# Mixture-of-experts layer: down products with the tokens stationary, an If on TensorE for the extra tokens, and an accumulating scatter of the gated rows

## The edit

1. **Down chunks.** The four chunks are now 512 rows by 512 columns of `w_down` each (`chunk_source`; `kh` is the half of the rows, `n` the half of the columns), read as 4 x 512 columns (`wide`). TensorE has the tokens' activations stationary (128 tokens) and 512 columns of weights moving, in three passes (high by high, low by high, high by low), into a bank `dn[n]` with the tokens on the partitions. The transposes of the result, the down bias in a block, and VectorE's sums of the down chunks are gone.
2. **An If on TensorE.** TensorE loads the block's number of tokens from a new table. Over 128, the gate and up chunks 1 to 7 have 160 tokens' width and every down chunk has a second set of three passes with the 32 extra tokens stationary; otherwise the width is 128 and there is no second set. Chunk 0 always has 160.
3. **Gates and scatter.** The token list carries the gate of each slot (7 columns instead of 2). ScalarE scales the finished rows by it (`y_take`), and GpSimd adds them to `acc_rows` in memory by two indirect DMAs with accumulation. `acc_rows` starts as `x2` plus the gated down biases, formed on TensorE and VectorE ahead of block 0. Slots without a token go to spare rows behind row 1024, also in `h_rows`.
4. **`sums`** takes a whole chunk (320 columns) in one instruction; `x_transposes` comes in two parts, all 128-row pieces of a part ahead of the 32-row ones; `xt` has two banks instead of three.
5. **`combine`** reads `acc_rows` once and normalizes.

```diff
 def chunk_source(w_gate_up, w_down, c_, e):
-        src = w_down[0, bass.ds(e, 1), :, (c_ - 2 * PAIR_CHUNKS) * CC:(c_ - 2 * PAIR_CHUNKS + 1) * CC]
+        kh, n = divmod(c_ - 2 * PAIR_CHUNKS, 2)
+        src = w_down[0, bass.ds(e, 1), kh * HALF:(kh + 1) * HALF, n * HALF:(n + 1) * HALF]
...
+                def scatter(buf, s):
+                    nc.gpsimd.indirect_dma_start(
+                        out=acc_rows, out_offset=bass.IndirectOffsetOnAxis(ap=idx_cur[0:SEG[s], s:s + 1], axis=0),
+                        in_=buf[:], in_offset=None, compute_op=ALU.add).then_inc(y_out, 16)
...
+                for t in range(TT):
+                    until(x2_ok, 2 * t + 2)
+                    pool.dma_start(acc_rows[t * P:(t + 1) * P, :], x2[:, t, :]).then_inc(acc_in, 16)
...
-                    until(yt_read, PC * b + PC)
-
-                    for s, n in enumerate(SEG):
-                        pool.dma_start(y_rows[bass.ds(row + s * P, n), :], y_st[s][:]).then_inc(y_out, 16)
+                    until(y_ok, 2 * b + 2)
+                    for s, buf in enumerate((y_main, y_ext)):
+                        scatter(buf, s)
                     if not last:
-                        head(b + 1)
+                        product(b + 1, 0)
                     until(y_out, 32 * b + 32)
                     pool.sem_inc(y_free, 1)
+                    if not last:
+                        take_list()
...
+                def y_take(b, n):
+                    act.wait_ge(mm_done, TILES * b + MM_AHEAD + MC * (GU + 2 + n) + MC)
+                    if n == 0:
+                        act.wait_ge(y_free, b + 1)
+                        act.wait_ge(cur_ok, b + 1)
+                    cols = slice(n * HALF, (n + 1) * HALF)
+                    nc.scalar.activation(y_ext[:, cols], mm[0:EXT, MC + n, :], ACT.Copy,
+                                         scale=gate_cur[0:EXT, 1:2]).then_inc(ext_read, 1)
+                    nc.scalar.activation(y_main[:, cols], dn[n][:], ACT.Copy, scale=gate_cur[:, 0:1]).then_inc(y_ok, 1)
...
                 def indices(turn):
                     dve.wait_ge(list_full, turn)
+                        dve.wait_ge(cur_ok, turn - 1)
...
+                def x_transposes(turn, groups):
+                    if groups[0] == 0:
+                        pe.wait_ge(rows_in, 32 * turn + 32)
+                    else:
+                        pe.wait_ge(x_lo_ok, XGS * turn + 1)
...
+                def chunk(b, c_, width):
+                    pe.wait_ge(lo_done, CHUNKS * b + c_ + 1)
+                    pe.wait_ge(sum_ok, GU * b + SUM_AHEAD + c_ - 1)
+                    if c_ == 1:
+                        pe.wait_ge(ext_read, 2 * b + EXT_AHEAD)
...
+                def down(b, c_, part, ext):
+                    kh, n = divmod(c_ - GU, 2)
+                    hi_, lo_ = wide(w_hi[c_ % SPLIT]), wide(w_lo[c_ % SPLIT])
+                    pe.wait_ge(a_lo_ok, PC * b + part[-1] // MC + 1)
+                    if part[0] == 4 * kh:
                         pe.wait_ge(lo_done, CHUNKS * b + c_ + 1)
+                    for ko in part:
+                        high, low = a_s[:, ko, 0, 0:P], a_s[:, ko, 1, 0:P]
+                        nc.tensor.matmul(dn[n][:], high, hi_[:, ko % 4, :], start=ko == 0, stop=False)
+                        nc.tensor.matmul(dn[n][:], low, hi_[:, ko % 4, :], start=False, stop=False)
+                        ins = nc.tensor.matmul(dn[n][:], high, lo_[:, ko % 4, :], start=False, stop=ko == KO - 1)
...
+                def block_products(b, last, width):
+                    ext = width > P
+                    for c_ in range(1, GU):
+                        chunk(b, c_, width)
                         if c_ == 2 and not last:
                             token_list(b + 2)
+                    early, late = range(4, 6), range(6, 8)
+                    down(b, GU, range(4), ext)
+                    if not last:
+                        x_transposes(b + 1, (0, 1))
+                    down(b, GU + 1, range(4), ext)
+                    if not last:
+                        x_transposes(b + 1, (2,))
+                    for part in (early, late):
+                        for c_ in (GU + 2, GU + 3):
+                            down(b, c_, part, ext)
...
                 def body(b, last):
+                    tokens = pe.value_load(k["block_tokens"][0:1, bass.ds(b, 1)], min_val=0, max_val=SLOTS)
+                    with pe.If(tokens > P):
+                        block_products(b, last, SLOTS)
+                    with pe.Else():
+                        block_products(b, last, P)
                     if not last:
-                        pe.wait_ge(x_lo_ok, len(XG) * b + 2 * len(XG))
-                        chunk(b + 1, 0)
-                    y_transposes(b, PC - 1)
+                        pe.wait_ge(x_lo_ok, XGS * b + 2 * XGS)
+                        chunk(b + 1, 0, SLOTS)
```

More of the change, by code:

```diff
@@ L95, in hybrid_moe_kernel @@
             route(nc, k, w_gate_up, w_down, b_gate_up, b_down, raw, raw_in)
-            experts(nc, k, w_gate_up, w_down, h_rows, y_rows, raw, raw_in)
-        combine(nc, k, g_final, y_rows, out_tiles)
+            experts(nc, k, w_gate_up, w_down, h_rows, acc_rows, raw, raw_in)
+        combine(nc, k, g_final, acc_rows, out_tiles)
 def three_passes(nc, out, still, moving, first, last):
@@ L1021, in experts @@
         a_s = sb("a_s", [P, KO, 2, SLOTS], F32R)
[L1022 removed]
+        half = [sb(f"half{i}", [P, MC, SLOTS]) for i in range(2)]
         gate = [sb(f"gate{i}", [P, MC, SLOTS]) for i in range(2)]
@@ L1230, in body @@
                                 a_high(b, j - 1)
-                        if c_ > 2 * PC + 1:
-                            y_rows_out(b, c_ - 2 * PC - 2)
-                        if c_ < CHUNKS or not last:
-                            halves(nb, nc_)
-                        if c_ == 2 * PC - 1:
-                            a_high(b, PC - 1)
-                        if c_ == 2 * PC + 1 and not last:
-                            x_high(b + 1)
-                    y_rows_out(b, PC - 1)
+                        if c_ < GU:
+                            halves(b, c_)
+                        if c_ == GU - 1:
+                            a_high(b, PC - 1)
+                        if not last:
+                            if c_ == GU:
+                                x_high(b + 1, 0)
+                                x_high(b + 1, 1)
+                            if c_ == GU + 1:
+                                x_high(b + 1, 2)
+                        if c_ == CHUNKS - 1:
+                            y_take(b, 0)
+                        if c_ == CHUNKS:
+                            if not last:
+                                halves(b + 1, 0)
+                            y_take(b, 1)
                 with act.Fori(0, final) as b:
@@ L1369, in x_transposes @@
[L1369 to L1375 removed]
+                    for t in range(TT):
+                        nc.tensor.matmul(lists[:, 0, 0:LIST_COLS], hot[:, t, 0:P], k["list_cols"][:, t, :],
+                                         start=t == 0, stop=t == TT - 1)
@@ L1409, in chunk @@
-                def chunk(b, c_, width=SLOTS):
-                    tiles(b, c_, range(KO), width)
-                def first_down_chunks(b, width):
-                    early, late, newest = range(KO - 2 * MC), range(KO - 2 * MC, KO - MC), range(KO - MC, KO)
-                    for c_, part in ((2 * PC, early), (2 * PC, late), (2 * PC + 1, range(KO - MC)),
-                                     (2 * PC, newest), (2 * PC + 1, newest)):
-                        pe.wait_ge(a_lo_ok, PC * b + part[-1] // MC + 1)
-                        tiles(b, c_, part, width)
@@ L1420, in _ @@
-                token_list(1)
-                x_transposes(0)
-                pe.wait_ge(mm_clear, 1)
-                pe.wait_ge(x_lo_ok, len(XG))
-                chunk(0, 0)
-                def chunks(b, last, width):
-                    for c_ in range(1, CHUNKS):
-                        if c_ == 2 * PC:
-                            first_down_chunks(b, width)
-                        elif c_ != 2 * PC + 1:
-                            chunk(b, c_, width)
+                            if s == 1:
+                                ins.then_inc(xt_full, 1)
@@ new lines, in _ @@
+                pe.wait_ge(mm_clear, 2)
+                token_list(1)
+                for n in range(2):
+                    for i in range(4):
+                        ins = nc.tensor.transpose(dn[n][0:E_, i * P:(i + 1) * P], k["gates"][:, 4 * n + i, :], k["ident"][:])
+                    ins.then_inc(gt_full, 1)
+                pe.wait_ge(gt_ok, 2)
+                for t in range(TT):
+                    for n in range(2):
+                        if t:
+                            pe.wait_ge(x2_ok, 2 * t + n - 1)
+                        nc.tensor.matmul(dn[n][:], gT[:, t * P:(t + 1) * P], k["bias_dn"][:, n * HALF:(n + 1) * HALF],
```

(12 more changed lines are left out.)

441 lines of the change are left out of this document (201 added, 240 removed).

## The computation

```python
logits = hf @ w_router + b_router                 # (1024, 32)
top_vals, top_idx = lax.top_k(logits, 4)
gates = jax.nn.softmax(top_vals, axis=-1)
# for each block of rows, all of one expert e:
gu   = xb @ w_gate_up[e] + b_gate_up[e]           # (rows, 2048)
gate = jnp.minimum(gu[:, :1024], 7.0)
up   = jnp.clip(gu[:, 1024:], -7.0, 7.0)
act  = gate * jax.nn.sigmoid(1.702 * gate) * (up + 1.0)
y    = act @ w_down[e] + b_down[e]                # (rows, 1024)
out  = segment_sum(y * row_gate[:, None], row_token, num_segments=1024)
x    = rms_norm(x + out, g_final)
```

## The kernel as it stood

| | |
|---|---|
| median of 3 runs | 2523.23 us (2523.14 to 2525.45) |
| the profiled execution: own time, span | 2527.22 us, 2525.5 us |
| PE matmul, weight load | 2337.2 us (93%), 2181.6 us (86%) |
| VectorE, ScalarE, GpSimd | 1820.3 us (72%), 1490.4 us (59%), 556.2 us (22%) |
| mean granted clock of TensorE | 0.925 of 2.4 GHz |
| TensorE: x16342 matmuls, of them in the expert chunks | 6144 pairs |
| memory read, written | 463.23 MB, 29.36 MB |

### Profiler output for the unedited kernel

How to read it: one execution, slowest core, us unless ns; L and a number is a source line. 1 busy time by engine, 2 the same in 40 slices (tenths; PEclk the granted TensorE clock), 3 DMA queues, 4 the chain that set the end, 5 groups by cost and what they waited for, 6 DMA issues and landing times. The chain is left out here.

```text
span 2525.5 us, 48860 instructions
## 1 busy us (share of the span) xinstructions
PE 2337.2 (93%) x16342; PEld 2181.6 (86%) x16342; DVE 1820.3 (72%) x2554; ACT 1490.4 (59%) x2229; POOL 556.2 (22%) x559
## 2 busy tenths in 40 slices
PE   7979999798699999999999999999999999999950
PEld 5767777687599999999999999999999999999950
DVE  4236766734687787888788788877777887777838
ACT  4133443411467777776777777676777776777622
POOL 0020211000222222232222223222222322222326
PEclk9978667698799999999999999999999999999975
DMA  3010000222687777788777777877777787777727
GB/s 129 9 35 17 17 0 0 73 105 78 217 258 243 250 251 245 254 261 257 234 253 252 247 253 255 262 238 251 250 251 245 253 263 245 243 252 256 256 74 278
DMA packets 439240, 493.13 MB, mean 195 GB/s; under 512 B 12385, under 2 KB 418401, under 8 KB 439169
## 3 DMA queue, kind: packets, MB, share of 16 engines
q1 hardware_dynamic: 422304, 433.90, 53.9%
q0 software_dynamic: 16896, 58.73, 6.2%
HBM read 463.23 MB, written 29.36 MB: 195 GB/s over the span
## 5 line engine op out<-in xcount | busy, mean ns | idle before, releaser
L1255 DVE TENSOR_TENSOR w_lo<-raw,w_hi 128x2048 fp32r<-128x2048 f32 x384 | 878.9, 2289 | 309.6 <-ACT w_hi L1170 278.5
L1402 PE MATMUL mm<-x_s,w_hi 128*128 128x320 f32 x4096 | 1068.5, 348 | 1.1 <-issue 1.1
L1404 PE MATMUL mm<-x_s,w_lo 128*128 128x160 f32 x4096 | 966.8, 236 | 0.0
L1404 PEld LDWEIGHTS mm<-x_s,w_lo 128*128 128x128 f32 x4096 | 784.5, 192 | 0.0
L1402 PEld LDWEIGHTS mm<-x_s,w_hi 128*128 128x128 f32 x4096 | 769.9, 188 | 2.6 <-issue 1.2
L1170 ACT ACTIVATE w_hi<-raw 128x2048 fp32r<-128x2048 f32 x384 | 732.1, 1907 | 7.5 <-PEq L860 7.1
L1402 PE MATMUL mm<-a_s,w_hi 128*128 128x320 f32 x2048 | 546.8, 351 | 0.0
L1404 PE MATMUL mm<-a_s,w_lo 128*128 128x160 f32 x2048 | 487.0, 238 | 0.0
L1404 PEld LDWEIGHTS mm<-a_s,w_lo 128*128 128x128 f32 x2048 | 397.3, 194 | 0.0
L1402 PEld LDWEIGHTS mm<-a_s,w_hi 128*128 128x128 f32 x2048 | 390.1, 191 | 0.9
L1127 POOL TENSOR_TENSOR sig<-gate,sig 128x320 f32<-128x320 f32 x128 | 244.0, 1906 | 433.3 <-ACT sig L1228 433.3
(11 more groups left out here) (211 smaller groups left out, 2879.7 us busy)
## 6 DMA issues: line engine op xcount, KB each, us to landing
raw<-in_w_gate_up SPq DMA_DIRECT2D x256, 1024.0 KB, 5.4
raw<-in_w_down SPq DMA_DIRECT2D x128, 1024.0 KB, 4.8
y_rows<-y_st POOLq DMA_DIRECT2D x32, 512.0 KB, 4.7
X<-in_x SPq DMA_DIRECT2D x8, 512.0 KB, 7.3
w_qk<-in_w_in SPq DMA_DIRECT2D x8, 512.0 KB, 4.7
w_raw<-in_w_out SPq DMA_DIRECT2D x8, 512.0 KB, 5.2
x<-in_x SPq DMA_DIRECT2D x8, 512.0 KB, 8.1
h_rows<-H SPq DMA_DIRECT2D x8, 512.0 KB, 2.6
```

Source lines behind the costliest of these rows:

```text
L1255: nc.vector.tensor_tensor(w_lo[c_ % SPLIT][:], raw[c_ % RAW][:], w_hi[c_ % SPLIT][:].bitcast(F32), ALU.subtract).then_inc(lo_done, 1)
L1402: nc.tensor.matmul(mm[t % BANKS][:, :, 0:width], hi_[:, ko, m * P:(m + 1) * P], in_s[:, ko, :, 0:width], start=ko == 0, stop=False)
L1404: ins = nc.tensor.matmul(mm[t % BANKS][:, 0, 0:width], lo_[:, ko, m * P:(m + 1) * P], in_s[:, ko, 0, 0:width], start=False, stop=ko == KO - 1)
```

## Expected

TensorE's instructions were taken to bound each block, 55.05 us. Blocks -88, ahead of block 0 +5 and tail -46 sum to -129, giving 2394 us against the median of 2523.2; range 2330 to 2465.

## Timing with the edit

The kernel now needs 2.8% less time.

| | |
|---|---|
| median of 4 runs | 2451.78 us (2450.0 to 2453.34) |
| the kernel before, on the same chip | 2523.24 us |
| ratio, 95% interval | 0.9715, 0.9698 to 0.9731 |
| forecast, range | 2394 us, 2330 to 2465 |
| the profiled execution: own time, span | 2451.07 us, 2449.4 us |

The change gained 71.5 us where 129 were forecast.

A forecast was written before the change was run, and what follows sets the result against it.

The forecast's parts named there:

- the free If: PE's sequencer ahead of chunk 1: load, register work and branches take 1.0 us, hidden by its lead; 0, uncovered up to 1.0.
- the first rival: VectorE and ScalarE set the narrow blocks: 50 us each, +58, 2452 us in all; chance 0.20.
- TensorE's own work: TensorE's instructions in each block, without waits: 43.6 us in a narrow block, 57.6 in a wide one.
- The copy's wait: Chunk 1 waits for ScalarE's second copy of `y_ext`, behind chunk 0's halves: 1.2 us in every block, bounds 0 and 1.6.
- x_low's wait: Second part of `x_transposes` waits for `x_low`, 8.3 us behind down's start: 1.3 us in narrow blocks, none in wide; bounds 0 and 2.
- VectorE's allowance: 0.5 us added to each narrow block because VectorE is nearly as busy as TensorE, making 46.6 us.
- My base of 1762: Time of all blocks in the kernel before: 32 blocks of 55.05 us make 1762 us.
- Ahead of block 0: Before chunk 0 of the first block: 16 float32 products of some 0.94 us each delay it, +5 us (0 to 14).
- Tail: From the last block to the end: combine falls from 75.8 to 26 us, last block ends 3.5 later; -46 (-40 to -50).
- the rival of the wide side: The If takes the wide side always, 32 blocks of 58.8 us: 2604 us; chance 0.02.
- the fourth: Scatter lands late (12 to 16 us), delaying GpSimd's product 1: up to 4 us a block, no change or little slower; chance 0.04.
- The jump's fetch: Each jump of PE's sequencer fetches code from memory: 5.0 us a block, +155, 2549 us; chance 0.05.

The follow-up runs named there:

- order_three: Changed kernel with chunk 11's hi and lo ahead of the last a_high and a_low, the extra tokens' copy first, and indices at the third step: 2363.27 us.
- ext_first: Changed kernel with ScalarE copying the second half of y (y_take) ahead of the two halves of chunk 0: 2415.1 us.
- idx_early: Changed kernel with VectorE's indices for the block after at the third step instead of the fourth: 2462.35 us.
- hi11_first: Changed kernel with a_high and a_low of the last product behind hi and lo of chunk 11, TensorE's order untouched: 2400.03 us.
- both: Changed kernel with TensorE's second x_transposes later and ScalarE's y_take copy ahead of the halves of chunk 0: 2391.68 us.
- gu_160: Changed kernel with all gate and up chunks 160 tokens wide, the If choosing only the down products: 2473.37 us.

## Looking back

### Why the prediction was right in sign and in the waits that it named, and 58 us off

The time lies in the range and the forecast named both new waits, the blocks' two lengths, the tail and the free If. But the range was wide, and the misses on TensorE's side went nearly all one way; nine of the 17 narrow blocks took more than the 50 us that the prediction gave as the sign of its being wrong, and their mean, 49.66, is just below it. The time came out at 2452, which is the first rival's total, but not by that rival's mechanism: VectorE is busy 39 to 41 of 50 us in narrow blocks, about as forecast, and in order_three, with 41.3 us, blocks take 45.5.

- **TensorE's own work.** Wide 58.02 against 57.6, narrow 44.62 against 43.6: of the 1.0 us, 112 pairs make 0.45 and 48 passes 0.2, the rest is in smaller parts. +17 us over the narrow blocks. The Trainium skill ("TensorE: Matmul & The Clock Gate", section "Back-to-back issue gap") gives N/2.4 + 2.5 ns as the isolated gap of N columns; the estimate worked out from it for the narrow pair was 0.216 us, and the trace disagrees with it by 8%. The rows' 0.230 was nearer.
- **The copy's wait:** 1.04 us in each block against 1.2. Right, and ext_first shows it to be real time.
- **x_low's wait:** a step that failed. The wait was right, its chain was mis-sized. I let `hi` of chunk 11 start 3.5 us behind the start of down, as in the earlier trace rows; it started 5.5 us behind it. The chain took 10.3 us instead of 8.3, and the stand 2.3 instead of 1.3, as TensorE came later too: +17 us. Of the chain's 2 us, 0.8 come from GpSimd's late product (idx_early); the rest was in the order of `a_high` ahead of `hi`, which I saw in the code and sized by a row of the kernel before, where chunks are 160 wide: TensorE is sooner through a narrow chunk, the chain is not.
- **The clock.** Left out of the blocks' forecast altogether, with no reason given. I priced stands by their length; behind them the clock fell in 11 of the 17 narrow blocks, 1.57 us each: +17 us. hi11_first, whose stands for x_low and for rows are 1.3 us at most, has none of it. That the falls come with stands is shown; what decides behind which of them the clock falls stays open, and their length does not: 2.54 us without a fall, 2.10 and 1.39 (in both) with one, and 1.94 with either outcome (gu_160).
- **Rows.** I let the gather be as early as before and did not look at `indices`, which the change had moved one step later; 0.7 us a narrow block, +11 us.
- **VectorE's allowance** of 0.5 us a narrow block was not needed: -8.5.
- These make 17 + 17 + 17 + 11, less 3 for the copy and 8.5: +51 against the 3.06 x 17 = 52 us by which the narrow blocks exceed the forecast. Wide blocks add 4. My base of 1762 was 9 us short of the 1770.8 that the kernel before took from chunk 0 to its last transposes, and this takes 9 off: the blocks gained 41 where 88 were forecast.
- **Ahead of block 0:** +16.4 against +5, and outside my bound of 14. This step failed by its price. A full float32 product was read as 0.94 us from a row at full clock; here TensorE ran at the low clock (0.50) and a product took 1.73, which is 12.6 us more for 16 products. A term whose clock is not known should have the price at the low clock as its bound.
- **Tail:** -51.5 against -46 (-40 to -50). `combine` was right (25.4 against 26). The +3.5 for a later end of the last block did not show: from TensorE's last instruction to `combine` there are 14.8 us, where there were 16.0.
- **Sums.** The two ends of the range do not follow from the stated bounds by adding: 2334 - 23 and 2452 + 26 would be 2311 to 2478. By its own terms (17 blocks longer by 12.2) the rival of the wide side gives 2601, not 2604. Neither changes what was measured against them.
- **Rivals.** The scatter lands in 6.3 us, not the 12 to 16 of the fourth, and a plain one changes nothing. The If takes both sides, 15 and 17 times. The jump's fetch: the two long branches, 5.02 and 3.26 us, are passed for the first time there, but so is the first jump to the narrow side, and it took 0.22; all others take 0.22 or less. The Trainium skill ("Runtime: NRT & Kernel Launch", section "Instruction fetch mechanics") says that a taken branch to a target outside the two pages at hand forces a fetch; the two long branches would fit this, the repeated jumps of 0.17 and 0.22 us show no such stall. What the sequencer did in these 5 us no run here shows.

### What to carry to other kernels

Make TensorE's work shorter and something that hung on its time comes late: go through each wait of its queue and ask how long its chain is from the last event that TensorE itself releases, not when it ended before. An order edit on the engines that are not the bound (here two lines moved, 52 us) can give more than a shorter instruction, and such gains neither add nor keep their sign: the same edit made one kernel 10.6 us slower (some 7.5 of it in the blocks) and gained 13 in another. A stand is priced with its clock: if rows show the granted clock falling behind stands, removing them is worth more than their sum says (here 1.57 us more in 11 of 17 blocks).

### What was not expected of the hardware

Behind a stand of TensorE of some 2 us the granted clock fell to 0.50 for some 3 us in some blocks and not in others, with stands of the same length (gu_160). One branch took 5.02 us the first time, later 0.17. An instruction of GpSimd and one of VectorE took longer where they met; timelines of both in the changed kernel:

```profile
915.26 2.65 POOL L1163 TENSOR_TENSOR sig<-gate,sig 128x320 f32<-128x320 f32 x1 [0.24 <-ACT sig L1251]
...
914.89 2.29 DVE L1285 TENSOR_TENSOR w_lo<-raw,w_hi 128x2048 fp32r<-128x2048 f32 x1
917.09 1.17 DVE L1319 TENSOR_TENSOR a_s<-glu,a_s 128x320 fp32r<-128x320 f32 x1
```

The product begins inside `lo` and ends 0.7 us behind it; the same product takes 1.19 us at 909.21, and `a_low` 0.48 at 924.89. That the one waits for the other is argued from these rows, not shown by a run.
